# One 128-row Toeplitz block per group of S5 channels: replicated left operand, one spill transfer instead of four

## The edit

Before, the Toeplitz product gave, for each of 4 pairs of groups, 32 rows by 128 columns (the first block row), evicted by one ACTIVATE into a strip that has 96 zero columns on its left, and four transfers, each with its own shift of the strip, wrote the 4x4 blocks. After, VectorE copies the 32 columns of the left operand four times (brep), TensorE multiplies with 128 columns of weights so that each pair of groups gives all 128 rows, the skip term is added by four products of 32 columns instead of one, four ACTIVATE instructions of 32 rows each put the shifted blocks into a full 128x512 tile, and one transfer writes it. Toep and skip tiles grow, and the semaphore counts three transfers for each slice instead of six.

```diff
--- before.py
+++ after.py
@@ -278,10 +278,12 @@
                 bb=bb, mbm=mbm, cam=cam, prod=prod, mbt=mbt,
                 b=sb(f"s5_b{m}", [P, 2, PAIRS, S5_GROUP], at=[o, o + 4096]),
                 bt=sb(f"s5_bbar_tmp{m}", [P, 2, PAIRS * S5_GROUP], at=[o + 5120, o + 9216]),
-                toep=sb(f"s5_toep{m}", [P, 3 * 32 + 4 * 32], at=at),
+                toep=sb(f"s5_toep{m}", [P, QUADS, 4, 32], at=at),
+                brep=sb(f"s5_brep{m}", [P, 2, QUADS, 4, 32], at=at),
                 ct=[sb(f"s5_c{m}_{i}", [P, 2, QUADS, S5_GROUP], at=a) for i, a in enumerate((at_bb, at))],
                 cin=sb(f"s5_c_in{m}", [P, 2, 2, 2, S5_STATE], at=at),
-                dsk=sb(f"s5_skip_diag{m}", [P, 32], at=at))
+                dsk=sb(f"s5_skip_diag{m}", [P, P], at=at),
+                eyes=sb(f"s5_skip_rows{m}", [P, 4, 32], at=at))
 
         MB = [mat_buffers(0, [o_mix + 8192, o_mix + WIDE], [o_vtok, end]),
               mat_buffers(1, [o_aq, o_aq + WIDE], [o_att, end])]
@@ -407,7 +409,7 @@
 
         def spilled(engine, m, j):
 
-            engine.wait_ge(mats_spilled[j % 2], 96 * (4 * m + j // 2) + 96)
+            engine.wait_ge(mats_spilled[j % 2], 48 * (4 * m + j // 2) + 48)
 
         def all_spilled(engine, m):
 
@@ -492,9 +494,8 @@
                 sp.dma_start(mat_part(d, "cam").rearrange("p (r q x) -> p (r q) x", r=2, q=QUADS),
                              MB[m]["cam"][:, j % 2, :, :, 1:5].rearrange("p r q n i -> p (r q) (n i)")
                              ).then_inc(mats_spilled[j % 2], 16)
-                for p in range(STRIDE):
-                    sp.dma_start(mat_part(d, "toep")[32 * p:32 * p + 32].rearrange("i (q x) -> q i x", q=QUADS),
-                                 MB[m]["toep"][:, 32 * p:32 * p + P]).then_inc(mats_spilled[j % 2], 16)
+                sp.dma_start(mat_part(d, "toep"), MB[m]["toep"][:].rearrange("p q t i -> p (q t i)")
+                             ).then_inc(mats_spilled[j % 2], 16)
 
             def spill_phase(ly, j):
 
@@ -775,14 +776,18 @@
                                             MB[m]["mbm"][:, ri, q].rearrange("p a b -> p (a b)"), ID[:])
                 last.then_inc(aux_full[h], 1)
                 h = aux_take(m, ("toep", j))
-                cam, mbm = MB[m]["cam"][:, j % 2], MB[m]["mbm"]
-                for ri in range(2):
-                    for q in range(QUADS):
-                        pe.matmul(AX_[32 * q:32 * q + 32, 2 * h, 0:P], mbm[:, ri, q, 0],
-                                  cam[:, ri, q, 0:4].rearrange("p a b -> p (a b)"),
-                                  start=(ri == 0), stop=False)
-                pe.matmul(AX_[:, 2 * h, 0:32], ID[:], MB[m]["dsk"][:], start=False, stop=True
-                          ).then_inc(aux_full[h], 1)
+                for q in range(QUADS):
+                    for ri in range(2):
+                        last = pe.matmul(AX_[:, 2 * h, P * q:P * q + P],
+                                         MB[m]["brep"][:, ri, q].rearrange("p a b -> p (a b)"),
+                                         MB[m]["cam"][:, j % 2, ri, q, 0:4].rearrange("p a b -> p (a b)"),
+                                         start=(ri == 0), stop=(ri == 1))
+                        if ri == 0:
+                            pe.matmul(AX_[:, 2 * h, P * q:P * q + 32],
+                                      MB[m]["eyes"][:].rearrange("p a b -> p (a b)"),
+                                      MB[m]["dsk"][:, 32 * q:32 * q + 32],
+                                      start=False, stop=False)
+                last.then_inc(aux_full[h], 1)
 
             def mat_turn(ly, b):
                 if ly or b not in MATS_AFTER:
@@ -1167,8 +1172,13 @@
                 act.activation(MB[m]["mbt"][:].rearrange("p r q m -> p r (q m)"), aslot(h), ACT.Copy
                                ).then_inc(aux_free[h], 1)
                 h = aux_result(act, m, ("toep", j))
-                act.activation(MB[m]["toep"][:, 3 * 32:], AX_[:, 2 * h, 0:P], ACT.Copy
-                               ).then_inc(aux_free[h], 1)
+                for p in range(STRIDE):
+                    rows = slice(32 * p, 32 * p + 32)
+                    last = act.activation(
+                        MB[m]["toep"][rows, :, STRIDE - 1 - p:STRIDE],
+                        AX_[rows, 2 * h].rearrange("p (q t i) -> p q t i", q=QUADS, t=STRIDE)
+                        [:, :, 0:p + 1], ACT.Copy)
+                last.then_inc(aux_free[h], 1)
 
             def c_turned(m, j):
 
@@ -1797,6 +1807,7 @@
                 bc = [CF[:, ri, m].unsqueeze(2).broadcast_to([P, PAIRS, S5_GROUP]) for ri in range(2)]
                 t = [BT[:, i].rearrange("p (q i) -> p q i", i=S5_GROUP) for i in range(2)]
                 complex_mult(BB[:, 0], BB[:, 1], bc[0], bc[1], SB_[:, 0], SB_[:, 1], t[0], t[1])
+                dve.tensor_copy(MB[m]["eyes"][:], EYE32[:].unsqueeze(1).broadcast_to([P, 4, 32]))
                 if m == 0:
                     dve.wait_ge(zeroed, 3)
                 else:
@@ -1808,7 +1819,7 @@
                 if j >= 2:
                     spilled(dve, m, j - 2)
                 MM, CAM, CT = MB[m]["prod"], MB[m]["cam"][:, j % 2], MB[m]["ct"][j % 2]
-                BB, MBM = MB[m]["bb"], MB[m]["mbm"]
+                BB, MBM, BREP = MB[m]["bb"], MB[m]["mbm"], MB[m]["brep"]
                 qs = slice(QUADS * j, QUADS * j + QUADS)
 
                 def products(x, powers, o_re, o_im, negate):
@@ -1840,7 +1851,10 @@
                 if j:
                     aux_result(dve, m, ("toep", j - 1))
                 products(BB[:, :, qs], 4, MBM[:, 0], MBM[:, 1], False)
-                link(dve.tensor_scalar(MB[m]["dsk"][:], EYE32[:], SD[:, m, j:j + 1], None, ALU.mult))
+                dve.tensor_scalar(MB[m]["dsk"][:], ID[:], SD[:, m, j:j + 1], None, ALU.mult)
+                for ri in range(2):
+                    last = dve.tensor_copy(BREP[:, ri], MBM[:, ri, :, 0:1].broadcast_to([P, QUADS, 4, 32]))
+                link(last)
                 dve.engine_nop().then_inc(mats_ready, 1)
 
             def s5_scan(ly, j):
```

## What the kernel has to compute

```python
bu_re = jnp.einsum('blgi,gni->blgn', ug, bb_re)      # input to state, and the same for bu_im
x_t = ab * x_(t-1) + bu_t                            # complex, diagonal, by an associative scan
y = jnp.einsum('blgn,gin->blgi', x_re, c_re) - jnp.einsum('blgn,gin->blgi', x_im, c_im)
y = y.reshape(B, L, S5_WIDTH) + d_skip * u
```

## Baseline

| | |
|---|---|
| time, median of 3 runs | 2006.25 us (2004.89 to 2010.93) |
| profiled execution | 2004.89 us, span 2003.0 us |
| TensorE busy | 1837.6 us (92%) |
| VectorE busy | 991.0 us (49%) |
| ScalarE busy | 684.6 us (34%) |
| GpSimd busy | 781.3 us (39%) |
| chain that ended last | PE 72%, DVE 12%, DMA 4%, POOL 4%, SyncE's queue 3%, ACT 3% |

### Its profile

The page is one execution under the profiler, slowest core; times in us unless marked ns, Lnnn a source line. Parts: engine busy times, 40 slices in busy tenths (PEclk is TensorE's granted clock), DMA queues, the critical chain, the costliest instruction groups (busy, mean ns, idle before and its releaser), DMA issues.

```text
span 2003.0 us, 29545 instructions
## 1 busy us (share of the span) xinstructions
PE 1837.6 (92%) x12367; PEld 1642.5 (82%) x12367; DVE 991.0 (49%) x1469; ACT 684.6 (34%) x1172; POOL 781.3 (39%) x475
## 2 busy tenths in 40 slices
PE   6977998999988998878998989989999799999996
PEld 4867898999988998878897977867788688778884
DVE  7995114723428983266553222174334489634223
ACT  3343223433633222232223551243446221223321
POOL 2645556333223323332332684653333322344440
PEclk8988998899998999989998998998999999999998
DMA  8455225222154545525452332442222745533331
GB/s 149 143 154 148 64 79 124 69 75 74 54 143 129 175 146 113 140 69 150 124 154 91 95 89 64 101 110 77 74 64 57 188 162 177 117 121 104 95 94 61
DMA packets 355899, 221.25 MB, mean 110 GB/s; under 512 B 49588, under 2 KB 346728, under 8 KB 353208
## 3 DMA queue, kind: packets, MB, share of 16 engines
q1 hardware_dynamic: 353464, 189.75, 35.9%
q10 hardware_dynamic: 2304, 29.62, 4.0%
HBM read 171.65 MB, written 38.50 MB: 105 GB/s over the span
## 4 chain that ended last, share of the span: by engine, by line
PE 72%; DVE 12%; DMA 4%; POOL 4%; SPq 3%; ACT 3%; issue 2%; ACTq 0%; DVEq 0%; POOLq 0%
PE ring L731 54%; PE ring L713 3%; DMA sb_w_raw<-in_w_in 3%; PE aux L948 2%; PE aux L870 2%; POOL sb_w_lo L616 2%; PE aux L1040 1%; PE aux L882 1%; DVE sb_s_mat_prod L1403 1%; PE aux L1027 1%; SPq L530 1%; DVE sb_s_gelu_lo L1403 1%; PE aux L993 1%; PE aux L969 1%; PE aux L756 1%
## 5 line engine op out<-in xcount | busy, mean ns | idle before, releaser
L616 POOL TENSOR_TENSOR sb_w_lo<-sb_w_raw,sb_w_hi 128x1024 fp32r<-128x1024 f32 x246 | 607.5, 2471 | 1124.2 <-ACT sb_w_hi L1099 1122.6
L1099 ACT ACTIVATE sb_w_hi<-sb_w_raw 128x1024 fp32r<-128x1024 f32 x246 | 259.5, 1056 | 591.3 <-DMA sb_w_raw<-in_w_in 375.7
L731 PE MATMUL ring<-sb_u_hi,sb_w_hi 128*128 128x264 f32 (+1 forms) x2144 | 378.1, 331 | 33.1 <-DVE sb_tmp_dve L1474 27.6
L731 PEld LDWEIGHTS ring<-sb_u_hi,sb_w_hi 128*128 128x128 f32 x2144 | 322.3, 204 | 66.6 <-DVE sb_tmp_dve L1474 29.3
L731 PE MATMUL ring<-sb_u_lo,sb_w_hi 128*128 128x264 f32 (+1 forms) x2144 | 345.0, 312 | 0.0
L731 PE MATMUL ring<-sb_u_hi,sb_w_lo 128*128 128x264 f32 (+1 forms) x2144 | 338.8, 308 | 0.0
L731 PEld LDWEIGHTS ring<-sb_u_lo,sb_w_hi 128*128 128x128 f32 x2144 | 305.4, 193 | 21.6
L731 PEld LDWEIGHTS ring<-sb_u_hi,sb_w_lo 128*128 128x128 f32 x2144 | 298.1, 188 | 21.0
L1131 ACT ACTIVATE sb_tmp_act<-ring 128x528 f32<-128x528 f32 (+1 forms) x112 | 67.4, 602 | 122.1 <-PE ring L731 107.6
L1333 ACT ACTIVATE sb_att_scores<-sb_att_scores,sb_att_neg_max 128x208 f32<-128x208 f32 x128 | 58.5, 458 | 92.1 <-DVE sb_att_neg_max L1670 92.1
L731 PE MATMUL ring<-sb_y_hi,sb_w_hi 128*128 128x264 f32 (+1 forms) x504 | 87.3, 322 | 0.0
(11 more groups left out here) (300 smaller groups left out, 2688.6 us busy)
## 6 DMA issues: line engine op xcount, KB each, us to landing
sb_w_raw<-in_w_in SPq DMA_DIRECT2D x166, 512.0 KB, 4.0
sb_s_loaded<-s_matrices ACTq DMA_DIRECT2D x16, 1808.0 KB, 7.4
s_matrices<-sb_s_phase SPq DMA_DIRECT2D x16, 528.0 KB, 3.0
s_matrices<-sb_s_mbt SPq DMA_DIRECT2D x16, 512.0 KB
s_matrices<-sb_s_ca SPq DMA_DIRECT2D x16, 512.0 KB
sb_w_raw<-in_w_gla_out SPq DMA_DIRECT2D x16, 512.0 KB, 3.9
sb_w_raw<-in_w_attn_out SPq DMA_DIRECT2D x16, 512.0 KB, 3.9
sb_w_raw<-in_s_w_glu SPq DMA_DIRECT2D x16, 512.0 KB, 3.9
```

The costliest lines, as they stand in the source:

```text
L616: pool.tensor_tensor(WL[:, w], WR[:, w], WH[:, w].bitcast(F32), ALU.subtract).then_inc(lo_ready, 1)
L731: last = pe.matmul(RING[:, 2 * r + hf, 0:c1 - c0], w[:, n % SLOTS, kt, :], moving(b[0], xx[:, kt], c0, c1), start=(term == 0 and kt == 0), ...
L1099: act.activation(WH[:, w], WR[:, w], ACT.Copy).then_inc(hi_ready, 1)
```

## Forecast, written ahead of the run

No single engine was taken to bound m = 0, TensorE m = 1 except its first slice. Terms -8 + 6.5 + 0.6 + 3 + 1 + 1 + 2, about plus 6, less 2 for earlier weight loads, gave 2010 us, range 2000 to 2020.

## Timing with the edit

Run time went up by 0.76%.

The changed kernel takes 2023.72 us (median, 2022.27 to 2028.53) against 2008.59 us for the kernel before on the same chip: ratio 1.0076, 95% interval 1.0053 to 1.0098, so about 15 us slower. The prediction was 2010 us, no difference that counts, with a range up to 2020.

The account below looks back on a forecast made before the run.

Parts of the forecast that it names:

- the gain of the single transfer: First layer's matrices (m = 0): three of four issues removed, each spill on the chain about 4 us shorter, twice: minus 8 us.
- weight loads issued earlier: SyncE, with fewer transfers to issue, also issues the weight loads earlier: 2 us taken off the sum.
- the preparation of the first slices: VectorE: 0.6 us for the replicated identity; m = 1's first slice pays 1.3 + 0.6 + 0.3 in full, plus 2.
- the price of the product: TensorE: product costs like eight 128-column transposes, 0.87 instead of 0.57 us, skip products about 0.2: plus 0.5 a slice.
- mostly hidden: TensorE's added 0.5 us a slice mostly hides behind a 1.02 us eviction: plus 1 in m = 0, plus 1 in m = 1.
- The copies on VectorE: Two copies, 0.5 to 0.6 us each, 1.3 a slice with wider skip tile; about five m = 0 slices on chain: plus 6.5.
- The four evictions: ScalarE: four evictions replacing one take 1.7 us together, 1.4 more, twice on the chain: plus 3 us.
- The way to slower: In m = 0 the spill stops mattering, VectorE alone sets the pace, all eight slices pay 1.3 us: about 2021 us.

## Review

### Why the prediction was wrong

The main cause is the wide Toeplitz product on TensorE, in the stage that makes the first layer's matrices. Put alone into the kernel before, it cost 7.4 us (ratio 1.0037, 1.0016 to 1.0058); taken out of the changed kernel, it gave back about 10 of the 15 us (from 1.0076 to 1.0027); put in for the second layer's matrices alone, it cost nothing (0.9997, 0.9978 to 1.0017). The prediction had 2 us for it. The second large miss is the gain of the single transfer: 8 us predicted, and 2 more for weight loads issued earlier, against 2.6 measured. Copies, evictions and the preparation of the first slices went the other way: predicted at about 12 us, they cost an estimated 8 (the 5.4 us of the changed kernel with the products of before, plus the 2.6).

- **The step that failed: the price of the product.** The prediction took eight products with 128 columns of weights to cost what eight 128-column transposes cost, 0.87 us, and added 0.5 us a slice with the skip terms. The trace of before contradicted it in the counts: the eight transposes leave 8 records (entries in the trace), the eight products 16. Before, those 16 took 0.57 us, 0.036 us each, because four results of 32 rows were computed side by side: the trace has them in groups of four that start within about 20 ns, a group every 0.11 to 0.13 us. With 128 columns of weights each record starts 0.11 us or more after the one before it: 2.11 us, 0.132 us each, 3.7 times as long, and 0.56 us of skip products. A slice went from 0.91 to 2.67 us at the full clock and from 1.58 to 5.12 at the half one, so the term was 1.8 to 3.5 us, not 0.5. On the chain of waits of the first layer's stage the product and its skip terms went from 3.2 to 17.3 us.
  The Trainium skill, in "TensorE: Matmul & The Clock Gate", section "Why this matters for your kernels", says that small products whose outputs start at different 32-partition groups run concurrently, and gives 2.38 times for three of them with 512 columns; this trace agrees that they do, with 3.7 times between its four narrow products side by side and the wide ones. The Trainium skill, on the same page in section "Terms", names a transpose mode that is four times faster for FP32; here eight transposes took 0.87 us and eight products 2.11, 2.4 times as long, so the direction agrees and the measured size decides; no row shows whether these transposes ran in that mode.
- **The second half of the same step: "mostly hidden".** It was right where the second layer's matrices are made: a wait of 11.4 us for ScalarE's eviction was there to be filled, and with the wide products there alone 2.5 us of it were left. In the changed kernel that stage grew by 0.9 us only, with the mean granted clock at 0.99 instead of 0.94. For the first layer's matrices, where the prediction allowed 1 us in all, the product is not hidden: that stage grew by 8.7 us, from 93.6 to 102.3. VectorE's next slice waits until the product has read its operand tile, which has one buffer. That wait did not exist before (VectorE waited 3.8 us there, for the spill alone); with the wide products alone it is 5.5 us. In the changed kernel it is 2.2 us, with VectorE busy for 90.9 us of the stage; without the copies it is 6.9, with 86.9 us. The mean granted clock of that stage was 0.84 before and 0.85 after: of the four slices whose product is on the chain, two took the 5.1 us of the half clock, one 4.3 and one 2.7.
- **The gain of the single transfer, predicted as 8 us.** Alone on the kernel before it gave 2.6 us by the ratio (0.9987, 0.9967 to 1.0007), which is not told from nothing. The issues did go away, but the landing took 4.45 us as before instead of 1 us less. Only 3.8 us of VectorE's waiting and 2.1 of ScalarE's hung on that transfer in this stage; with the single transfer none of VectorE's and 0.8 of ScalarE's was left. A shorter spill gives way to VectorE's own work, which is nearly as long. The durations on the chain were read right; that all of them come off the time was the error. The 2 us for earlier weight loads are part of what this kernel measured, and no run shows them by themselves.
- **The copies on VectorE, predicted as the largest loss.** The prediction had two copies a slice at 1.0 to 1.2 us, on the chain in five of the first layer's eight slices. In the trace after, five slices are on the chain, at 0.68 to 2.88 us, 6.2 us together: the size on the chain was right. Without the copies the changed kernel was only about 3 us faster (1.0061 against 1.0076), within the overlap of the intervals; in its trace VectorE waits longer for the product, 6.9 us instead of 2.2, which takes back a part of what the copies leave free. The first slice of the second layer paid 1.2 us, where 2 were predicted.
- **The four evictions.** The size was right: 1.7 us predicted, 1.69 measured in the chain, though on it once and not twice. One eviction of the whole result, 0.60 us, instead of four gave about 3 us (1.0060 against 1.0076), again not clear of the scatter.
- **The way to slower that the prediction named** (VectorE alone sets the pace for the first layer's matrices) came out near in time, 2021 against 2023.7 us, by luck rather than by its mechanism: the spill did matter less, with one landing on the chain instead of two, but what was added between VectorE's slices is TensorE's product, 14 us more on the chain, ahead of the copies with 6.2.

What stays open: the shares of copies and evictions. Together with the transfer they cost 5.4 us (1.0027, 1.0014 to 1.0041, with the products of before); how this divides was not resolved. In that kernel VectorE is busy for 90.9 of the 96.0 us of the first layer's stage and has no wait for a product or a spill there, so the copies may cost more without the wide product than with it: the parts do not simply add. The rest of the difference between the two profiled spans is 4.3 us between the stages and 5.4 us after the last matrix was made, with the granted clock lower by about 0.01. No run tests this, but the stretch between the stages took 5 and 8 us longer than before also in the profiles of two kernels whose first-layer stage was not longer (single transfer; wide products for the second layer alone), so it is put down to the executions.

### What to carry to other kernels

Price a product by rows of the same kind: same width of weights, same number of records for each instruction, and look whether the rows at hand ran side by side. Replacing four 32-row products that share the array with full-width ones multiplies TensorE's time even where the instruction count stays the same: 3.7 times here. The same extra work was free where a wait stood behind it, and cost 7 to 10 us, for 14 to 16 us of added TensorE time, where a single-buffered tile hands it on to the next engine. A shorter transfer gives only as much as the next chain behind it allows.

### What the runs showed of the hardware that was not expected

- Four FP32 products of 32 columns of weights run side by side: 0.036 us a record against 0.132 with 128 columns, at the full clock.
- With the added TensorE work the clock stayed up: in the stage of the second layer's matrices the granted clock went from 0.94 to 0.99, and 7.6 us of further busy time lengthened it by 0.9 us. In the profiles of the other six kernels it was 0.94 with narrow products there and 0.97 to 0.99 with wide ones.
- The landing of the spills on the chain took 4.45 and 4.47 us as the last of four transfers of strips and 4.45 us as one transfer of the whole tile.
